# The keys' norm by a logarithm and an exponential, and one gate product moved into the attention

### What does this kernel compute?

```python
def _rwkv7_time_mix(p_shift, mu, w0, w2, a0, a2, g2, k_k, k_a, r_k, ln_w, ln_b):
    ...
    a = jax.nn.sigmoid(a0 + al @ a2)
    g = jax.nn.sigmoid(gl) @ g2
    ...
    kk = heads(k * k_k)
    kk = kk / jnp.maximum(jnp.sqrt(jnp.sum(kk * kk, axis=-1, keepdims=True)), 1e-12)
    k = k * (1.0 + (a - 1.0) * k_a)
    ...
    bonus = (jnp.sum(r_h * k_h * r_k, axis=-1, keepdims=True) * v_h).reshape(B, S, RWKV_W)
    return ((y + bonus) * g).astype(p_shift.dtype)
...
merged = jax.nn.sigmoid(gate_a) * (o_attn @ w_branch_attn[l]) + jax.nn.sigmoid(gate_r) * (o_rwkv @ w_branch_rwkv[l])
```

### What was edited?

The 128 columns of gate chunk 0 are multiplied in four pieces of two contraction steps each, one piece in each of the attention's units 13 to 16, into bank 0; ScalarE copies the sum out raw and takes its sigmoid in `prepare`, where only chunks 1 to 3 are left. The head sums move between the two halves of the LoRA gate's product. VectorE clamps the sum of squares straight from PSUM at 1e-24; ScalarE then computes exp(-0.5 ln(x)), and VectorE's clamp at 1e-12 and its reciprocal go. ScalarE's three exponentials of the decays move ahead of its copies of the LoRA gate and of the turned v. The wait for `bonus_done` moves from before the first recurrence products to before the first gate product of the recurrence. In the lines for VectorE the clamps stand behind the scan.

```diff
@@ sparse_tensor, sparse_scalar
+        FIRST_GATE_AT = {13: (0, 1), 14: (2, 3), 15: (4, 5), 16: (6, 7)}
...
+                def first_gate(cs):
+                    if cs[0] == 0:
+                        p2_ready(pe, GATE0)
+                        pe.wait_ge(sem("sa_biased"), 13)
+                    for c in cs:
+                        last = pe.matmul(ps[0][:, 0:S], p2(GATE0)[:, c, 0:P], hT[:, c, :], start=(c == 0), stop=(c == KC - 1))
+                    if cs[-1] == KC - 1:
+                        last.then_inc(sem("pj_psum"), 1)
...
                     if u < 16:
                         turn(u)
+                    if u in FIRST_GATE_AT:
+                        first_gate(FIRST_GATE_AT[u])
                     if u == 1:
...
+                act.wait_ge(sem("pj_psum"), at("gate0_psum"))
+                act.activation(gates_sb[:, 0, 0, :, :], ps[0][:, 0:S].rearrange("p (t n) -> p t n", t=NT), ACT.Copy).then_inc(
+                    sem("pj_out"), 1)
@@ prepare_tensor
+                pe.wait_ge(sem("pj_out"), at("gate0_out"))
...
                 for c in range(4):
+                    if c == KK_SUMS_AT:
+                        pe.wait_ge(sem("prep_vec"), at("kk_sq", 1))
+                        for n in range(2):
+                            last = pe.matmul(ps[6 + n][:, :], headones[:, :], t2_[:, n * 512:(n + 1) * 512], start=True, stop=True)
+                        last.then_inc(sem("prep_psum"), 1)
...
-                pe.wait_ge(sem("prep_vec"), at("kk_sq", 1))
-                for n in range(2):
-                    last = pe.matmul(ps[6 + n][:, :], headones[:, :], t2_[:, n * 512:(n + 1) * 512], start=True, stop=True)
-                last.then_inc(sem("prep_psum"), 1)
...
-                p2_ready(pe, GATE0)
-                for m in range(4):
+                for m in range(1, 4):
...
                 pe.wait_ge(sem("prep_vec"), at("rk_done", 1))
-                pe.wait_ge(sem("prep_act"), at("kk_root", 1))
@@ prepare_scalar
+                act.wait_ge(sem("prep_vec"), at("kk_floor", 1))
+                act.activation(bonus, bonus, ACT.Ln).then_inc(sem("prep_act"), 1)
+                act.wait_ge(sem("prep_act"), at("kk_log", 1))
+                act.activation(bonus, bonus, ACT.Exp, scale=-0.5).then_inc(sem("prep_act"), 1)
+                act.activation(eP, LL, ACT.Exp).then_inc(sem("prep_act"), 1)
+                act.activation(eN, LL, ACT.Exp, scale=-1.0).then_inc(sem("prep_act"), 1)
+                act.wait_ge(sem("prep_vec"), at("logprev", 1))
+                act.activation(ePrev, ePrev, ACT.Exp).then_inc(sem("prep_act"), 1)
                 act.wait_ge(sem("prep_psum"), at("gate_psum", 1))
...
-                act.wait_ge(sem("prep_psum"), at("kk_psum", 1))
-                for n in range(2):
-                    last = act.activation(bonus[:, n * 512:(n + 1) * 512], ps[6 + n][:, :], ACT.Sqrt)
-                last.then_inc(sem("prep_act"), 1)
...
-                act.wait_ge(sem("prep_vec"), at("logdecay", 1))
-                act.activation(eP, LL, ACT.Exp).then_inc(sem("prep_act"), 1)
-                act.activation(eN, LL, ACT.Exp, scale=-1.0).then_inc(sem("prep_act"), 1)
-                act.wait_ge(sem("prep_vec"), at("logprev", 1))
-                act.activation(ePrev, ePrev, ACT.Exp).then_inc(sem("prep_act"), 1)
-                for n in range(2):
-                    act.wait_ge(sem("side_gate"), n + 1)
-                    act.activation(gates_sb[:, 0, 2 * n:2 * n + 2, :, :], ps[2 + n][:, :].rearrange("p (k t n) -> p k t n", k=2, t=NT),
-                                   ACT.Sigmoid).then_inc(sem("side_gate_out"), 1)
+                act.wait_ge(sem("pj_out"), at("gate0_out"))
+                act.wait_ge(sem("side_gate"), 1)
+                act.activation(gates_sb[:, 0, 0, :, :], gates_sb[:, 0, 0, :, :], ACT.Sigmoid)
+                act.activation(gates_sb[:, 0, 1, :, :], ps[2][:, S:2 * S].rearrange("p (t n) -> p t n", t=NT),
+                               ACT.Sigmoid).then_inc(sem("side_gate_out"), 1)
+                act.wait_ge(sem("side_gate"), 2)
+                act.activation(gates_sb[:, 0, 2:4, :, :], ps[3][:, :].rearrange("p (k t n) -> p k t n", k=2, t=NT),
+                               ACT.Sigmoid).then_inc(sem("side_gate_out"), 1)
@@ prepare_vector
                 v.tensor_tensor_scan(LL, t1, ePrev, 0.0, ALU.mult, ALU.add).then_inc(sem("prep_vec"), 1)
+                v.wait_ge(sem("prep_psum"), at("kk_psum", 1))
+                for n in range(2):
+                    ins = v.tensor_scalar(bonus[:, n * 512:(n + 1) * 512], ps[6 + n][:, :], 1e-24, None, ALU.max)
+                ins.then_inc(sem("prep_vec"), 1)
...
                 v.wait_ge(sem("prep_act"), at("kk_root", 1))
-                v_step(v.tensor_scalar(bonus, bonus, 1e-12, None, ALU.max))
-                v_step(v.reciprocal(bonus, bonus))
                 v_step(v.tensor_tensor(kk, kk, bonus, ALU.mult))
@@ recur_tensor
                     if m % 4 == 0:
                         p2_ready(pe, GATE0 + m // 4)
+                    if i == 0:
+                        pe.wait_ge(sem("prep_vec"), at("bonus_done", 1))
...
                 pe.wait_ge(sem("prep_vec"), at("r_tilde", 1))
-                pe.wait_ge(sem("prep_vec"), at("bonus_done", 1))
```

More of the change, by code:

```diff
@@ L2378, in build @@
         COUNTED = {
-            "pj_psum": ("pj_q", "pj_q", "pj_kp", "pj_kv", "pj_qi", "pj_ki", "tail_psum"),
-            "pj_out": ("pj_q_out", "pj_q_out", "kp_out", "pj_kv_out", "q_sq", "lat_sq", "lat_sq", "lat_root", "q_root", "pj_qi_out", "pj_ki_out", "tail_out"),
+            "pj_psum": ("pj_q", "pj_q", "pj_kp", "pj_kv", "pj_qi", "pj_ki", "tail_psum", "gate0_psum"),
+            "pj_out": ("pj_q_out", "pj_q_out", "kp_out", "pj_kv_out", "q_sq", "lat_sq", "lat_sq", "lat_root", "q_root", "pj_qi_out", "pj_ki_out", "tail_out", "gate0_out"),
             "norm_vec": ("lat_ms", "lat_normed", "q_ms", "q_normed", "k_ms", "k_normed"),
@@ L2384, in build @@
             "turn_out": ("latT_done", "latT_done", "qT_done", "qT_done", "qT_done", "qT_done", "kT_done", "kT_done", "kT_done", "kT_done", "oa_out"),
-            "prep_psum": ("w_psum", "a_psum", "gate_psum", "kk_psum", "tok_psum", "bonus_psum", "tok_psum", "tok_psum", "tok_psum"),
-            "prep_act": ("tanh", "sgl", "wa_out", "wa_out", "wa_out", "wa_out", "wa_out", "wa_out", "wa_out", "wa_out", "gate_out", "kk_root", "tok_out", "eP", "eN", "ePrev", "tok_out", "tok_out", "tok_out"),
-            "prep_vec": ("kk_sq", "logdecay", "logprev", "rk_done", "tilde", "tilde", "tilde", "r_tilde", "bonus_done"),
+            "prep_psum": ("w_psum", "a_psum", "kk_psum", "gate_psum", "tok_psum", "bonus_psum", "tok_psum", "tok_psum", "tok_psum"),
+            "prep_act": ("tanh", "sgl", "wa_out", "wa_out", "wa_out", "wa_out", "wa_out", "wa_out", "wa_out", "wa_out", "kk_log", "kk_root", "eP", "eN", "ePrev", "gate_out", "tok_out", "tok_out", "tok_out", "tok_out"),
+            "prep_vec": ("kk_sq", "logdecay", "kk_floor", "logprev", "rk_done", "tilde", "tilde", "tilde", "r_tilde", "bonus_done"),
         }
@@ L3017, in build @@
         EXPM = math.exp(-0.5)
+        KK_SUMS_AT = 2
         if True:
```

### Where does the old version spend its time?

One profiled execution on the slowest core, in us unless ns is written; L12 is line 12 of the kernel. 1 busy time (PEld: TensorE's weight loads), 2 busy tenths in 40 slices (PEclk: granted clock), 3 DMA queues, 4 the chain that ended last, 5 costly groups with the idle time before them and its releaser, 6 DMA issues.

```text
span 1207.6 us, 15161 instructions
## 1 busy us (share of the span) xinstructions
PE 996.9 (83%) x6045; PEld 560.8 (46%) x6045; DVE 439.5 (36%) x1056; ACT 237.9 (20%) x591; POOL 41.6 (3%) x95
## 2 busy tenths in 40 slices
PE   6999999999999999999999999977464646464748
PEld 3578655444444447776788765523121212121213
DVE  1479756222221169967824553401010110101011
ACT  2233412111111232246212101311010101010101
POOL 0000100000000010100103200000000000000000
PEclk9999999999999999998999999989786878787878
DMA  9985998999999999323041359899999999999997
GB/s 344 356 318 210 386 347 357 395 425 429 428 427 430 406 366 410 118 101 140 1 130 62 120 199 421 311 429 421 425 421 428 419 429 420 428 421 427 422 425 288
DMA packets 80238, 405.73 MB, mean 336 GB/s; under 512 B 15833, under 2 KB 23318, under 8 KB 58552
## 3 DMA queue, kind: packets, MB, share of 16 engines
q1 hardware_dynamic: 80184, 404.99, 83.4%
HBM read 402.74 MB, written 2.23 MB: 335 GB/s over the span
## 4 chain that ended last, share of the span: by engine, by line
PE 53%; DMA 35%; DVE 6%; issue 2%; SPq 2%; ACT 1%; POOL 0%; DVEq 0%; ACTq 0%
DMA side<-in_expert_w_down 10%; DMA side<-in_expert_w_up 9%; DMA side<-in_expert_w_gate 7%; DMA ring<-in_expert_w_gate 7%; PE ps L2158 7%; PE ps L1710 5%; PE ps L947 4%; PE ps L2426 4%; PE ps L3266 3%; PE ps L2166 2%; PE ps L3751 2%; PE ps L1376 2%; PE ps L2147 2%; PE ps L1768 1%; PE ps L977 1%
## 5 line engine op out<-in xcount | busy, mean ns | idle before, releaser
L1710 PE MATMUL ps<-ring,hT_sb 128*32 128x512 f32 x672 | 127.8, 729 | 158.7 <-DMA ring<-in_expert_w_gate 53.6
L1710 PEld LDWEIGHTS ps<-ring,hT_sb 128*32 128x32 f32 x672 | 32.7, 131 | 248.2 <-issue 248.2
L2158 PE MATMUL ps<-ring,hT_sb 128*64 128x512 f32 x448 | 113.2, 595 | 0.3 <-DMA ring<-in_expert_w_gate 0.2
L1860 DVE TENSOR_TENSOR tmp<-ps,tmp 128x512 f32<-128x512 f32 x8 | 5.5, 692 | 187.7 <-ACT tmp L1848 187.7
L1710 PE MATMUL ps<-side,hT_sb 128*32 128x512 f32 x224 | 65.5, 750 | 0.0
L947 PE MATMUL ps<-hT_sb,ring 128*128 128x256 f32 x256 | 60.0, 385 | 2.3 <-DVE hT_sb L474 2.3
L2158 PEld LDWEIGHTS ps<-ring,hT_sb 128*64 128x64 f32 x448 | 35.3, 137 | 51.9 <-issue 51.8
L1834 ACT ACTIVATE hT_sb<-ps,modc 128x128 f32<-128x128 f32 x64 | 24.1, 457 | 168.2 <-PE ps L1681 168.2
L2166 PE MATMUL ps<-ring,tmp 128*64 128x512 f32 x256 | 56.7, 595 | 0.0
L947 PEld LDWEIGHTS ps<-hT_sb,ring 128*128 128x128 f32 x256 | 47.0, 190 | 13.0 <-issue 5.7
L2426 PE MATMUL ps<-hT_sb,ring 128*128 128x256 f32 x224 | 51.5, 383 | 0.0
(11 more groups left out here) (584 smaller groups left out, 1587.6 us busy)
## 6 DMA issues: line engine op xcount, KB each, us to landing
ring<-in_expert_w_gate SPq DMA_DIRECT2D x12, 4096.0 KB, 20.6
ring<-in_expert_w_down SPq DMA_DIRECT2D x22, 2048.0 KB, 18.1
ring<-in_expert_w_up SPq DMA_DIRECT2D x11, 4096.0 KB, 31.7
ring<-in_expert_w_up SPq DMA_DIRECT2D x18, 2048.0 KB, 16.1
ring<-in_expert_w_down SPq DMA_DIRECT2D x7, 4096.0 KB, 20.2
ring<-in_expert_w_gate SPq DMA_DIRECT2D x12, 2048.0 KB, 18.8
side<-in_ada_w SPq DMA_DIRECT2D x18, 1024.0 KB, 6.5
ring<-in_w_in SPq DMA_DIRECT2D x8, 2048.0 KB, 9.9
```

Of the source, the lines that this page charges most:

```text
L1710: last = pe.matmul(bank[es, :], xg[:, c, es], w[e][:, c, :], start=(c == 0), stop=(c == KC - 1))
L2158: last = pe.matmul(bank[e * SLOTS:(e + 1) * SLOTS, :], xg[:, c, e * SLOTS:(e + 1) * SLOTS], dst(e, j, par)[:, c, :], start=(c == 0), stop= ...
```

### What were the times without the change?

| | us |
|---|---|
| median of 3 runs | 1210.65 (1208.84 to 1212.37) |
| the profiled execution's own time | 1209.35 |
| its span in the trace | 1207.6 |
| TensorE matmul busy | 996.9 |
| VectorE busy | 439.5 |
| ScalarE busy | 237.9 |
| DMA, mean over the span | 336 GB/s |

### What did the forecast say?

The prediction took TensorE to bind in `prepare` once VectorE's reciprocal went: 4.1 us gained there less 2.0 us of attention delay, net 2.1, so 1210.65 - 2.1 = 1208.5 us, range 1205.5 to 1211.2.

### Did it help?

The kernel now needs 0.6% less time.

| kernel | median, us | range, us | runs |
|---|---|---|---|
| before | 1211.34 | 1208.84 to 1213.15 | 7 |
| changed | 1205.35 | 1200.69 to 1206.60 | 7 |

The ratio is 0.994, with a 95% interval of 0.9921 to 0.9958. The changed kernel is 5 to 10 us faster. The forecast was 1208.5 us in a range of 1205.5 to 1211.2, so the gain was more than twice the 2.1 us foreseen.

A forecast was written before the change was run, and what follows sets the result against it.

The forecast's parts named there:

- I put the delay of the attention's end at 2.0 us.: Attention units 13 to 16: the moved chunk's four pieces, 0.89 us each, only partly fit idle waits, delaying the end 2.0 us.
- a TensorE without a gap: Attention units 14 and 15: TensorE has no idle time there to take the moved chunk's pieces of 0.89 us each.
- 4.1 us earlier: End of `prepare`: TensorE is through at about 580.3, so first recurrence products start there instead of at 584.37 us.
- The bonus wait: End of `prepare`: TensorE's last turns end at 582.9 us, 1.5 us before the first recurrence product at 584.37.
- ScalarE's last copies of the turns just keep up: End of `prepare`: ScalarE's copies just keep pace with recurrence products that start 4.1 us earlier.
- The feared extra table load: ScalarE in `prepare`: a 1.28 us load, with gate copy and sigmoids, could take back 1.8 of the 4.1 us.
- arrives whole: From the recurrence to the end: a shift there reaches the total time in full, giving 1210.65 - 2.1 = 1208.5 us.

The follow-up runs named there:

- the second measurement: The changed kernel run once more, nothing altered, beside the follow-up kernels and the kernel before: median 1205.72 us over 6 runs, ratio 0.9955 to the kernel before.

### Why was the prediction wrong?

**Main cause.** The changed kernel is 5.4 to 7.3 us faster (ratios 0.9955 and 0.9940, measured twice). At one and the same clock its parts add up to 2.6 us: `prepare` (from the last attention output to the first recurrence product) got 5.1 us shorter, the attention (from its first to its last output) 1.9 us longer, and the recurrence up to the merge 0.6 us longer. The rest, about half, is TensorE's granted clock, which the prediction left out. The kernel before loses time at the lower level (1.2 GHz) in the attention's second half and just behind it; the chunk's pieces fill the gaps there. The number that shows it: with products of the same size added in the same units, whose result nobody reads, and nothing removed, the kernel before became 2.4 us faster (0.9980, 0.9961 to 1.0000), where durations at one clock say 1.9 us slower. In its trace the clock was 1.00 from 520 to 560 us; it was 0.91, 0.87 and 0.91 in the three traces without such work. Over all executions the mean clock of the span was 0.9311 with these products, 0.9285 in the changed kernel and 0.9266 in the kernel before.

**The step that failed: "I put the delay of the attention's end at 2.0 us."** It is the term for gate chunk 0, moved in four pieces into the attention's last units, and it was booked as a pure loss. The size was about right at the full clock: 29.3 us from first to last output with the pieces, against 29.1 us without them but with one stretch at the lower clock, worth 1.7 us, in it; so 1.9 us by this estimate. A trace without the pieces and with three stretches gives the same: 32.45 - 3 x 1.7 = 27.35 us. But in the five traces with such pieces no stretch began in these units, and none behind them. In the trace before a second one ran into `prepare`: that stage took 31.07 us, and the same work at the full clock 29.74 us. With the chunk alone moved the sum of both stages fell from 60.21 to 59.05 us, and the kernel was 1.3 us faster (0.9989, 0.9976 to 1.0002). So beside this trace of before the term of +2.0 us should have been about -1.2 us. The rows misled here: the prediction found "a TensorE without a gap" in units 14 and 15, where much of its busy time was time at half the clock. The 16 small products of the projection's tail (L2435) took 1.84 us there, and 1.07 us in the changed kernel.

**The first recurrence products "4.1 us earlier", by VectorE's shorter chain and TensorE's shorter work in `prepare`: right mechanism, somewhat more.** The reciprocal of 6.57 us left VectorE's chain, TensorE became the bound, and the chunk's move out took its share. The stage went from 29.74 us at the full clock to 24.66 us, 5.1 us; the other 1.3 us of the traced 6.4 are the clock. The prediction summed TensorE's work from 558.3 us, where the product for `a` ended in the trace before, to 580.3 us. That product ended 5.0 us behind the last output, because a stretch at the lower clock lay between; in the changed kernel it was 3.4 us, and the work behind it took 21.3 us where the sum had 22.0. These two, 1.6 and 0.7 us, are what the trace gained beyond the 4.1. VectorE did not leave the chain wholly: the head sums waited 0.17 us for its squares of the keys.

Most of this comes only with the parts together. With the chunk back in `prepare` TensorE has 3.5 us more to do, and the stage took 29.31 us in the trace, about 28.0 us without the lower clock in it, an estimate. With the chunk alone moved, VectorE with its reciprocal holds it at 29.74 us.

**The bonus wait.** The prediction saw TensorE stand 1.5 us before the first products for the bonus product. With the wait alone moved the stage from the last output to the first product took 28.50 us, against 29.74 us with the wait in its old place and the clock full in both: 1.2 us.

**"ScalarE's last copies of the turns just keep up": missed by a little.** The feared extra table load did not come, as there are four before and after. The second group of products starts 1.46 us after the first and waits for the copy; it started right behind it before. From the first product to the merge it takes 0.6 us more (121.5 against 120.9 us).

**A shift ahead of the merge "arrives whole": right.** From the merge to the end it is 502.2 to 502.6 us in every trace, whatever shifts ahead of it.

**The sum.** At the full clock in both kernels: -5.1 + 0.6 + 1.9 = -2.6 us, where the prediction had -2.1. The trace of before holds another 3.0 us of lower clock, 1.7 in the attention and 1.3 in `prepare`. Against the changed kernel's trace without such a stretch that makes 53.96 - 60.21 + 0.6 = -5.7 us, close to the 5.4 us of the second measurement. The changed kernel's first trace had two stretches as well, and its stages are only 57.33 - 60.21 + 0.6 = -2.3 us shorter. So the 5.7 us hold for one pair of traces; over many executions the mean clocks put the clock's share at about 2.3 us, which with the 2.6 makes 4.9.

**What stays open.** The moved chunk doesn't settle the clock: one of the changed kernel's two traces had two stretches, at 530 and 540 us, ahead of the units that the pieces fill. How often each kernel has none, one, two or three isn't known from a trace or two of each, so the clock's share is an estimate: 2.3 us by the mean clocks, 3.0 us by the trace of before, and 4.3 us (2.4 + 1.9) by the ratio with the useless products, with an interval from 1.9 to 6.6 us. Stretches also occur ahead of the change, where the programs are the same: from about 434 or 469 us in five of eight traces and not in the one with the useless products. Part of the measured gains may lie there, and why isn't known. Whether it pays to fill the gaps of the earlier units too is open: with one more unread product in six of them the mean clock rose from 0.9285 to 0.9320 and the median was 1202.60 us, but the ratios to before, 0.9950 and 0.9955 without them, can't be told apart.

### What carries over to other kernels?

Before a duration is used in a sum, look at the granted clock of the stretch it comes from: a busy TensorE at 1.2 GHz looks full and isn't. In a stage of short dependent steps, work put into TensorE's gaps can cost less than its durations say, or nothing, if it keeps the clock up. A dummy product of the same size tells the clock's share from the work's. Judge such a change by many executions, their mean clocks, and stage intervals between fixed events, since one trace can hold more or fewer stretches at the lower clock than the next.

### What did the runs show of the hardware?

- The same program got different clocks from run to run: in the changed kernel 0.91 once and 1.00 once from 520 to 560 us, with 32.67 and 29.30 us from first to last output. In the eight traces it fell nine times between the first attention output and the first recurrence product, each time within 0.9 us behind an idle gap of 0.44 to 1.00 us between short products, and it came back after TensorE had been busy without a gap. The same gaps often passed without a fall. The Trainium skill, "TensorE: Matmul & The Clock Gate", section "Part 1: The HAM clock gate", says that activity releases the throttle, and that its timing runs free of the kernel, so that the same kernel differs by run; the two traces of the changed kernel agree.
- Adding 3.5 us of useless TensorE work made a kernel 2.4 us faster (0.9980, 0.9961 to 1.0000), with a mean clock of 0.9311 against 0.9266.
- ScalarE loaded a table between a logarithm and an exponential, 1.28 us. It cost nothing here, as VectorE reached the keys' norm at 569.10 us and the exponential, started at 567.79 us, was done by then.
